# Placing the second sequence's norm scaling four places earlier in the first attention, in a two-layer hybrid encoder

### What does this kernel compute?

```
h = rms_norm(x)
proj = h @ w_in                       # 13 groups of columns
attn = axial GQA attention (8 heads, 2 kv heads, 512 x 512 scores)
gla  = bidirectional gated linear attention (4 heads)
mls  = bidirectional mLSTM (4 heads)
x = x + concat(attn, gla, mls) @ w_out
u = centred_dwconv3(rms_norm(x) @ w_up);  gate, val = split(u)
x = x + (silu(gate) * val) @ w_down
```

### What was edited?

`DOUBLE_FILLS` goes from 10 to 18: the halves of four more items of run 0's own projection stand two to a place (places 5 to 8), so that its 40 halves end with place 30 and not 34. `ATT_REST` is now the fixed 4 and no longer what is left of attention: the bare places with the scaling are 31 to 34. Token halves of run 1 begin with place 35, so attention's last places are paired with halves 0, 1 and 2, and place 38 is the bare one behind half 2. From place 39 to 65 the pairing is as before (only with halves of a higher number); place 66, bare before, has a half; the halves are used up with place 97 (before: 101), and ten places, 98 to 107, run bare at the end (before: six). The matmuls themselves, the loads and the other engines' operations are the same.

```diff
-DOUBLE_FILLS = 2 * (SB + 1)
+DOUBLE_FILLS = 2 * (SB + 5)
...
 def place_after(fill):
     return fill >= DOUBLE_FILLS or fill % 2 == 1
...
-ATT_REST = ATT_PLACES - sum(place_after(fill) for fill in range(2 * (E_ALL - OWN_FIRST)))
+ATT_REST = KT // 2
```

### What did one profiled run look like?

The page is one execution under the profiler, slowest core; times in us unless marked ns, Lnnn a source line. Parts: engine busy times, 40 slices in busy tenths (PEclk is TensorE's granted clock), DMA queues, the critical chain, the costliest instruction groups (busy, mean ns, idle before and its releaser), DMA issues.

```text
span 2810.5 us, 39449 instructions
## 1 busy us (share of the span) xinstructions
PE 2673.4 (95%) x16160; PEld 2208.9 (79%) x16160; DVE 1721.0 (61%) x2584; ACT 1256.7 (45%) x1905; POOL 947.9 (34%) x392
## 2 busy tenths in 40 slices
PE   6998989999999999999999999999998999999998
PEld 6777887777777889867878788986787788788887
DVE  4776656677875454467777545437787654744444
ACT  3453542564663333265574433336646533333332
POOL 2321223322323434422322344442232244444442
PEclk9999999999999999999999999999999999999999
DMA  4211132211213233311221323231121322232222
GB/s 162 76 49 36 52 118 94 75 49 57 74 60 105 98 117 97 102 53 53 69 67 53 120 93 132 84 105 42 64 68 54 103 91 93 91 124 98 92 96 75
DMA packets 71532, 234.89 MB, mean 84 GB/s; under 512 B 7720, under 2 KB 9896, under 8 KB 71224
## 3 DMA queue, kind: packets, MB, share of 16 engines
q1 hardware_dynamic: 63872, 216.83, 22.9%
q10 hardware_dynamic: 7480, 15.53, 1.8%
HBM read 220.80 MB, written 8.39 MB: 82 GB/s over the span
## 4 chain that ended last, share of the span: by engine, by line
PE 75%; DVE 15%; ACT 6%; issue 3%; DMA 1%; SPq 0%; ACTq 0%; DVEq 0%
PE ps L468 21%; PE ps L469 20%; PE ps L470 20%; PE ps L855 3%; PE ps L711 2%; PE ps L721 2%; DVE x L1728 1%; PE ps L654 1%; DVE prob L1778 1%; DVE accv L1647 1%; DVE accv L1644 1%; DVE sqsum L1504 1%; PE ps L766 1%; ACT whi L977 1%; PE ps L742 1%
## 5 line engine op out<-in xcount | busy, mean ns | idle before, releaser
L462 POOL TENSOR_TENSOR wlo<-raw,whi 128x1024 fp32r<-128x1024 f32 x388 | 947.7, 2453 | 1835.7 <-ACT whi L977 1835.7
L468 PE MATMUL ps<-hh,wlo 128*128 128x512 f32 x1968 | 795.7, 404 | 8.1 <-issue 5.7
L470 PE MATMUL ps<-hh,whi 128*128 128x512 f32 x1968 | 774.5, 394 | 0.0
L469 PE MATMUL ps<-hl,whi 128*128 128x512 f32 x1968 | 774.4, 394 | 0.0
L977 ACT ACTIVATE whi<-raw 128x1024 fp32r<-128x1024 f32 x388 | 399.5, 1051 | 117.5 <-PE ps L470 85.0
L468 PEld LDWEIGHTS ps<-hh,wlo 128*128 128x128 f32 x1968 | 374.3, 190 | 98.0 <-issue 21.7
L470 PEld LDWEIGHTS ps<-hh,whi 128*128 128x128 f32 x1968 | 373.5, 190 | 81.0
L469 PEld LDWEIGHTS ps<-hl,whi 128*128 128x128 f32 x1968 | 374.4, 190 | 77.2 <-issue 3.6
L1728 DVE TENSOR_TENSOR x<-x,ps 128x512 f32<-128x512 f32 x352 | 238.9, 685 | 241.3 <-PE ps L470 240.6
L468 PE MATMUL ps<-acth,wlo 128*128 128x512 f32 x688 | 278.9, 405 | 14.5 <-DVE x L1728 11.7
L469 PE MATMUL ps<-actl,whi 128*128 128x512 f32 x688 | 270.8, 394 | 0.0
(11 more groups left out here) (226 smaller groups left out, 3338.7 us busy)
## 6 DMA issues: line engine op xcount, KB each, us to landing
raw<-d_w_ffn SPq DMA_DIRECT2D x264, 512.0 KB, 3.2
raw<-d_w_units SPq DMA_DIRECT2D x124, 512.0 KB, 3.3
d_x_out<-x SPq DMA_DIRECT2D x32, 256.0 KB, 4.2
x<-d_x_in ACTq DMA_DIRECT2D x2, 2048.0 KB, 11.2
x<-d_x_out ACTq DMA_DIRECT2D x2, 2048.0 KB, 13.4
x<-d_x_in SPq DMA_DIRECT2D x8, 256.0 KB, 5.5
x<-d_x_in SPq DMA_DIRECT2D x4, 512.0 KB, 4.8
mR<-d_sel ACTq DMA_DIRECT2D x4, 400.0 KB
```

Of the source, the lines that this page charges most:

```text
L462: pool.tensor_tensor(wlo[:, u % SPLIT, :, :], raw[:, u % RAW, :].rearrange("p (k c) -> p k c", k=KT), whi[:, u % SPLIT, :, :].bitcast(F32) ...
L468: pe.matmul(out, stat[1], mov[0], start=first, stop=False)
L469: pe.matmul(out, stat[0], mov[1], start=False, stop=False)
L470: return pe.matmul(out, stat[0], mov[0], start=False, stop=last)
```

### What were the times without the change?

| | |
|---|---|
| time, median of three | 2813.58 us |
| profiled execution: time, span | 2812.36 us, 2810.5 us |
| PE busy | 2673.4 us (95%) |
| DVE, ACT, POOL busy | 1721.0 (61%), 1256.7 (45%), 947.9 us (34%) |
| granted TensorE clock, 200 to 240 us, 240 to 280 us | 0.88, 0.94 of full speed |
| granted TensorE clock, 360 to 380, 380 to 400, 400 to 420 us | 1.00, 0.95, 0.71 of full speed |

### What happened to the run time?

The edit cost 0.51% of the run time.

The changed kernel takes 2828.64 us (median; 2822.03 to 2829.36) against 2813.58: the ratio is 1.0051, 95% interval 1.0036 to 1.0065, so it is slower, by some 14 us (15.1 us by the medians). Its profiled execution took 2829.01 us, with a span of 2827.2 us.

A forecast was written before the change was run, and what follows sets the result against it. TensorE, busy for 95% of the span with unchanged work, was taken as the bound, so only its idle time in two stretches counts: 1.5 + 5 - 0.7 = about 6 us more, 2819.5 us, range 2813 to 2825.

The forecast's parts named there:

- The bare steps with the scaling: First attention, four bare places with the scaling, moved two pairs earlier: about the same TensorE idle time, 9 to 10 us.
- the last pairs: End of attention, three halves between the pairs: the place left bare behind the third waits about 1.5 us.
- The way in which the time was to stay at 2814 us: Attention's last pairs behind the scaling: waits covered, clock full earlier, 5 to 6 us back; chance of within 0.2%: 0.4.
- The bare end: Ahead of the out projection, four halves fewer: 2.9 us more before the gather, about 1 us exposed twice; about 5 us more.
- The step that failed: Linear attention, place 66: the half now ahead of it may hide up to 1.4 us; counted as 0.7 us less.

### Why was the prediction wrong?

The prediction summed TensorE's idle time in two stretches: the steps of the first attention that run bare, with no matmuls of a projection between them, while the second sequence is scaled (+1.5 us), and the bare steps ahead of the out projection (+5 us). It took off 0.7 us for one step of linear attention that had gained a half (a group of 12 projection matmuls), and came to 2819.5 us, with 2825 as the upper bound. Measured were 2828.64 us, a ratio of 1.0051 (1.0036 to 1.0065). The direction was right; the size forecast, 6 us, was less than half of the measured 14.

The main cause of the measured time: each half came four steps (three halves) earlier against linear attention, and with them ScalarE's share of the halves, the evacuations and weight splits, came to stand in ScalarE's queue in front of the copies of the k tokens that TensorE needs next. One of these splits waits for TensorE itself to finish two halves; ScalarE stood 2.62 us, and TensorE then 3.12 us. The stretch of linear attention grew by 11.9 us with one half (1.4 us) more in it, so 10.5 us net: 3.6 us of idle time (the waits for the k tokens add 4.5 us, those for other engines fell by 0.9) and 6.9 us in which the same matmuls ran at a granted clock of 0.87 instead of 0.96. With ScalarE taking its share of a step ahead of its share of a half, and all else as changed, the kernel took 2814.36 us, ratio 1.0003 (0.9993 to 1.0012), and the stretch 73.87 us at full clock; that is 4.0 us less than before the change, which is why the whole came out even though the end stayed bare. With only the one split put off by four halves it took 2821.06 us, 7.6 us less. In the kernel before the change the same two edits win nothing (ratios 1.0017 for the order and 1.0010 for the split), so the loss is one of the shift and not of the splits as such. The Trainium skill, PSUM — Partial Sum Buffer, section Engine vs sequencer instructions, calls ScalarE's queue strict FIFO; ScalarE's rows agree: the last exponential of the first direction, whose input and buffer VectorE had ready at 253.93 us, starts only at 257.75 us, behind the split that waited.

Point by point:

- The bare steps with the scaling would cost about the same two pairs of blocks earlier, and the last pairs a little more, together 1 to 2 us. Right: these steps wait 8.85 us instead of 9.35, the last bare step 0.87 us, and the whole attention came out 1.0 us longer net of its three halves, which is within the difference between traces. Those halves do hide work: with the last four steps run bare, the changed kernel's attention is 8.8 us longer than before. The way in which the time was to stay at 2814 us, with the last two waits of 2.70 and 1.76 us covered, did not come: they are 1.06 and 2.90 us.
- The bare end would cost 5 us: two waits of about 1 us, and 6.9 us where 3.95 were. Right to a tenth for the waits (0.98, 0.98 and 6.86 us). With the bare end alone (the kernel before, with four steps of mLSTM left out of the pairing, so that ten steps run bare at the end) the kernel took 2819.78 us, 5.1 us more than before. That this meets the term too is in part luck: the term left out the clock, at which the numerators in front of the last wait took 8.33 us there instead of 4.58, and mLSTM, with the four halves moved into it, came out 2.5 us shorter net. In the changed kernel the stretch grew by 7.2 us net, with the numerators at 6.51 us.
- The step that failed: linear attention was put at nothing but the gain of 0.7 us from the half more at one step. It was taken as unchanged, since each other step had a half ahead of it as before, only one with a higher number. On TensorE the halves are alike. On ScalarE they are not: every fourth brings an evacuation and some bring splits, which may wait. Shifted by three, these met another step of the chain. The half more had a wait of 2.8 us at its step, which is gone, mainly since two operations of VectorE ahead of it no longer run beside GpSimd's part of the weight splits (0.48 us each instead of 2.49 and 2.48); one of 2.0 us stands a few rows later. The stretch as a whole was put at -0.7 us and measured +10.5.
- The prediction priced idle time alone. In this stretch the clock cost nearly twice as much as the added waits.

What stays open: by ratios, the bare end run alone (5.3 us) and the early split put off (7.9 us) make 13 of the 14 us; but the intervals of these ratios are some 3 and 5 us wide to either side, and that the two add up is assumed. The rest, among it the second direction's 1.33 us wait, was not run by itself. Why the new order of ScalarE made linear attention shorter than it was before the change (no wait for the k tokens, the wait of 2.8 us gone, full clock), and why it slows the kernel before by 4 us (there it puts splits in front of another step that VectorE and then TensorE wait for), is read from the traces and not isolated. That GpSimd's splits are what slows VectorE's operations beside them is read from the traces alone, too.

### What carries over to other kernels?

When filling work is shifted against a chain that several engines walk in step, list for every engine what each piece of filling brings into its queue, and at which step of the chain it now lands; pieces that look alike on TensorE may differ on ScalarE by an evacuation or a load that blocks. Look above all for waits in which a helper engine waits for TensorE: in front of a step that TensorE itself waits for, such a wait is paid as idle time, though before the shift it cost nothing (here ScalarE stood 5.06 us for TensorE before the first split, behind the copies, and TensorE waited for none of it). Then see which operations GpSimd's part of a piece runs beside. And count a wait with the clock behind it.

### What did the runs show of the hardware that was not expected?

In linear attention 3.6 us more of idle time went with 6.9 us more of busy time for the same matmuls: the granted clock of the stretch fell from 0.96 to 0.87. Where ScalarE took its part of a step first and the waits for the k tokens were gone, it was 1.00, and PE's busy time 71.1 us with the one half more, against 81.2 us. The two levels show in single rows of the changed kernel: 16 matmuls of the attention's values (L721) take 1.09 us at a granted clock of 1.00 and 1.97 us at 0.50, behind a wait of 3.93 us. Of the 15.9 us between the changed kernel and the one with ScalarE reordered in this stretch, 10.0 us are busy time and 5.9 us idle time.

The length of a wait alone doesn't tell what clock follows. Behind a wait of 2.02 us for VectorE, 8 matmuls of linear attention (L766) took 1.88 us in the changed kernel (granted clock 0.53) and 1.10 us in the one with ScalarE reordered (1.00). And the 40 numerators of the last head took 4.68, 6.51, 6.72 and 8.33 us in the four kernels in which the same two waits of 0.98 us stand ahead of them.

Some of VectorE's operations take longer beside GpSimd's weight splits, others don't. Those of L1845 and L1847 took 2.49 and 2.48 us beside them in the kernel before and 0.48 us each without them in the changed kernel; a scan (L1860) took 2.68 us beside and 1.21 us without, both in the changed kernel. The 14 operations of the state chain (L1828) took 2.76 us either way: beside a split in the kernel with ScalarE reordered, without one in the kernel before.
